# Slot table of a top-2 expert layer built by one-hot products instead of a scatter and a read back

### What is the reference?

```python
def hierarchical_moe(h, w_rg, b_rg, w_rexp, b_rexp, w1, w3, w2):   # T = 1024 tokens, TOP_K = 2, 32 experts
    g_logits = (xf @ w_rg + b_rg).astype(jnp.float32)
    g_sel = jnp.argmax(g_logits, axis=-1)
    ...
    top_v, top_i = lax.top_k(e_in, TOP_K)
    e_w = jax.nn.softmax(top_v, axis=-1) * g_w[:, None]
    e_idx = g_sel[:, None].astype(jnp.int32) * EXPERTS_PER_GROUP + top_i.astype(jnp.int32)
    ...
    def expert_block(args):
        tok, e = args
        xb = xpad[tok]
        hb = jax.nn.silu(xb @ w1[e]) * (xb @ w3[e])
        return hb @ w2[e]
    ...
    y = jnp.zeros((T + 1, D), jnp.float32).at[row_tok].add(
        yb.reshape(NP, D).astype(jnp.float32) * row_w[:, None])

def reference(...):
    ...
        h = h + mix @ w_out[i]
        h = h + hierarchical_moe(rms_norm(h, ln2[i]), w_rg[i], b_rg[i], w_rexp[i], b_rexp[i],
                                 w1[i], w3[i], w2[i])
        h = h + jax.nn.sigmoid(h @ w_pg[i] + b_pg[i]) * (p[i] @ w_ple[i])
```

### What does the change do?

The 128 slots of each expert are now computed on chip. For each token tile and each of the two choices, VectorE builds a one-hot matrix of the rank (token x slot) and a mask of the expert scaled with the token's number less 2048 (token x expert); TensorE multiplies them (`slot_tokens`) into a slot x expert table, and VectorE adds the tiles' tables to a sum that starts at 2048, the mark of an empty slot. The scatters to DRAM stay for the overflow loop, and their wait moves to that loop. The load back and its transpose go.

```diff
--- before.py
+++ after.py
@@ -1258,14 +1258,19 @@
 
         from_, to_ = t2(E).bitcast(u32), t2(E).bitcast(u32)
         idf, idg = small[:, 1040:1072], t2(E)
-        tokrow = small[:, 1072:1200]
+        slot_row = R1[:, 11296:11424]
+        tok_sum = R1[:, 11424:11456]
+        tokneg = R1[:, 11456:11472].rearrange("p (c t) -> p c t", c=2)
+        rank2 = R1[:, 11472:11474]
+        onehot = [sgv[:, 256 + c * P:256 + (c + 1) * P] for c in range(2)]
+        tokmask = small[:, 1072:1200].rearrange("p (u c e) -> p u c e", u=2, c=2)
         tab = small[:, 1200:1232].bitcast(i32)
         cnt, nov, cum = [small[:, a:a + E] for a in (1232, 1264, 1296)]
         ej, bj, jj = [small[:, a:a + OVER] for a in (1328, 1344, 1360)]
         more_signals("d", tuple("x_loaded%d" % t for t in range(NT)) + (
             "mixT_hi", "p_loaded", "wple_loaded", "pT_psum", "pT", "ple_psum", "ple", "wr_loaded", "const", "tok_zero", "s_tr",
             "mix_ss", "mix_rms", "mixn", "mix_tr", "mixT", "h0_psum", "h_psum", "h0", "h", "h_ss", "h_rms", "ln2b_loaded", "ple_stored0", "ple_stored1", "hn",
-            "xf_stored0", "xf_stored1", "hn_tr", "hnT", "lg_psum", "lg", "mask", "rank_psum", "dest", "tok_stored", "tok_loaded", "tok_tr", "pT_stored",
+            "xf_stored0", "xf_stored1", "hn_tr", "hnT", "lg_psum", "lg", "mask", "rank_psum", "dest", "tok_stored", "onehot", "tok_psum", "pT_stored",
             "idx", "gexp", "pool", "dve", "msum", "zero"), "d")
         for letter, names in (
                 ("e", ("dve", "xg_loaded0", "xg_loaded1", "xT_psum", "xT_hi", "xT_lo", "up_psum", "silu", "act", "actT_psum", "actT_hi",
@@ -1336,6 +1341,7 @@
             load_w13(sp, 2, 0)
             load_w13(sp, 2, 1)
             sp.wait_ge(s["didx"], 1)
+            sp.wait_ge(s["dtok_zero"], 16)
             load_w2(sp, 2)
 
         def d_pool(pool):
@@ -1349,6 +1355,9 @@
             pool.iota(e_grp, pattern=[[1, EG], [0, EPG]], base=0, channel_multiplier=0, allow_small_or_imprecise_dtypes=True)
             pool.iota(e_base, pattern=[[S, E]], base=0, channel_multiplier=0, allow_small_or_imprecise_dtypes=True)
             pool.iota(tokid, pattern=[[S, 2], [P, NT]], base=0, channel_multiplier=1, allow_small_or_imprecise_dtypes=True)
+            pool.iota(slot_row, pattern=[[1, P]], base=0, channel_multiplier=0, allow_small_or_imprecise_dtypes=True)
+            pool.iota(tokneg, pattern=[[S, 2], [P, NT]], base=-2 * S, channel_multiplier=1, allow_small_or_imprecise_dtypes=True)
+            pool.memset(tok_sum, float(2 * S))
             pool.iota(jj, pattern=[[1, OVER]], base=0, channel_multiplier=0, allow_small_or_imprecise_dtypes=True)
             pool.memset(lg, NEG)
             pool.memset(msum, 0.0)
@@ -1361,7 +1370,6 @@
                     pool.wait_ge(s["ddest"], t + 1)
                     pool.indirect_dma_start(tok_d, bass.IndirectOffsetOnAxis(ap=dest[:, t, c:c + 1], axis=0),
                                             tokid[:, c, t:t + 1], None).then_inc(s["dtok_stored"], 16)
-            pool.wait_ge(s["dtok_stored"], 16 * 2 * NT)
 
         def d_act(act):
             def mix_high(t):
@@ -1425,8 +1433,6 @@
             ple_out(1)
             high_w13(act, 0, 0)
             ple_out(2)
-            act.wait_ge(s["dtok_stored"], 16 * 2 * NT)
-            act.dma_start(tokrow[0:E, :], tok_d.rearrange("(e s) o -> e (s o)", e=E)[:, 0:P]).then_inc(s["dtok_loaded"], 16)
             high_w13(act, 0, 1)
             high_w2(act, 0)
             ple_out(3)
@@ -1460,6 +1466,8 @@
                     dve.wait_ge(s["dwr_loaded"], 64)
                     dve.wait_ge(s["dconst"], 1)
                 b = 7 if t < NT - 1 else 0
+                if t >= 1:
+                    lk(dve.tensor_tensor(tok_sum, tok_sum, PS[:, 7, 64:64 + E], ALU.add))
                 dve.tensor_tensor(lg[:, 0:EG], PS[:, b, 0:EG], rbias[:, 0:EG], ALU.add)
                 lk(dve.tensor_tensor(lg[:, 8:], PS[:, b, EG:EG + E], rbias[:, EG:], ALU.add))
                 lk(dve.max(g8, lg[:, 0:8]))
@@ -1479,17 +1487,24 @@
                 if t >= 1:
                     dve.wait_ge(s["drank_psum"], t)
                 link(dve, "dmask", dve.tensor_tensor(mm, o1, o2, ALU.add))
+                for c, m in enumerate((o1, o2)):
+                    dve.tensor_scalar(tokmask[:, t % 2, c, :], m, tokneg[:, c, t:t + 1], None, ALU.mult)
 
             def place(t):
 
                 dve.wait_ge(s["drank_psum"], t + 1)
+                link(dve, "dmsum", dve.tensor_tensor(msum, msum, mm, ALU.add))
                 lk(dve.tensor_tensor(rk_, PS[:, 2, 256:256 + E], e_base, ALU.add))
                 dve.tensor_tensor(o1, o1, rk_, ALU.mult)
                 lk(dve.tensor_tensor(o2, o2, rk_, ALU.mult))
                 dve.tensor_reduce(slots_f[:, t, 0:1], o1, AX.X, ALU.add)
                 lk(dve.tensor_reduce(slots_f[:, t, 1:2], o2, AX.X, ALU.add))
+                lk(dve.scalar_tensor_tensor(rank2, i12, float(-S), slots_f[:, t, :], ALU.mult, ALU.add))
+                if t >= 1:
+                    dve.wait_ge(s["dtok_psum"], t)
+                dve.tensor_scalar(onehot[0], slot_row, rank2[:, 0:1], None, ALU.is_equal)
+                dve.tensor_scalar(onehot[1], slot_row, rank2[:, 1:2], None, ALU.is_equal).then_inc(s["donehot"], 1)
                 dve.tensor_copy(dest[:, t, :], slots_f[:, t, :]).then_inc(s["ddest"], 1)
-                link(dve, "dmsum", dve.tensor_tensor(msum, msum, mm, ALU.add))
 
             dve.wait_ge(s["dmix_rms"], 3)
             lk(dve.reciprocal(stat[:, 22:23], stat[:, 8:9]))
@@ -1533,8 +1548,8 @@
             lk(dve.reciprocal(wts[:, :, 0], gsum))
             lk(dve.tensor_tensor(wts[:, :, 1], wts[:, :, 0], vdiff, ALU.mult))
             low_w13(dve, 0, 0)
-            dve.wait_ge(s["dtok_tr"], 1)
-            lk(dve.tensor_copy(idf, PS[:, 0, 64:64 + E]))
+            dve.wait_ge(s["dtok_psum"], NT)
+            lk(dve.tensor_tensor(idf, tok_sum, PS[:, 0, 64:64 + E], ALU.add))
             lk(dve.tensor_scalar(idg, idf, float(S), -float(S), ALU.is_ge, ALU.mult))
             lk(dve.tensor_tensor(idg, idg, idf, ALU.add))
             dve.tensor_copy(from_, idg)
@@ -1581,6 +1596,14 @@
                 for k in range(KD):
                     last = pe.matmul(PS[:, 7 if t < NT - 1 else 0, 0:EG + E], hnT[t % 2][:, k * P:(k + 1) * P], wr[:, k, :], start=k == 0, stop=k == KD - 1)
                 last.then_inc(s["dlg_psum"], 1)
+
+            def slot_tokens(t):
+
+                pe.wait_ge(s["donehot"], t + 1)
+                for c in range(2):
+                    last = pe.matmul(PS[:, 7 if t < NT - 1 else 0, 64:64 + E], onehot[c], tokmask[:, t % 2, c, :],
+                                     start=c == 0, stop=c == 1)
+                last.then_inc(s["dtok_psum"], 1)
 
             def ranks(t):
 
@@ -1665,6 +1688,11 @@
                 if t >= 1:
                     if t == 1:
                         pe.wait_ge(s["dwr_loaded"], 64)
+                    if 2 <= t < NT:
+                        slot_tokens(t - 2)
+                    if t == NT:
+                        ranks(NT - 2)
+                        slot_tokens(NT - 2)
                     logits(t - 1)
                 if t + 2 < NT:
                     flip_s(t + 2)
@@ -1673,15 +1701,12 @@
                 if t == NT - 1:
                     flip_p(1)
                 if t == NT:
-                    ranks(NT - 2)
                     embed(1)
                     ranks(NT - 1)
             embed(2)
-            pe.wait_ge(s["ddest"], NT)
+            slot_tokens(NT - 1)
             pe.wait_ge(s["dmsum"], NT)
             pe.matmul(PS[:, 7, 128:128 + E], ones, msum, start=True, stop=True)
-            pe.wait_ge(s["dtok_loaded"], 16)
-            pe.transpose(PS[:, 0, 64:64 + E], tokrow[0:E, :], ident[0:E, 0:E]).then_inc(s["dtok_tr"], 1)
             embed(3)
 
         xg = [R1[:, 8192:9216], R1[:, 9216:10240]]
@@ -1974,6 +1999,7 @@
                 sp.wait_ge(s["oy_stored"], j * 16 + 16)
             sp.wait_ge(s["etab"], 1)
             sp.wait_ge(s["ey_stored"], 16 * E)
+            sp.wait_ge(s["dtok_stored"], 16 * 2 * NT)
             few(sp, step)
 
         def o_pool(pool):
```

### What did one profiled run look like?

The page is one execution under the profiler, slowest core; times in us unless marked ns, Lnnn a source line. Parts: engine busy times, 40 slices in busy tenths (PEclk is TensorE's granted clock), DMA queues, the critical chain, the costliest instruction groups (busy, mean ns, idle before and its releaser), DMA issues.

```text
span 1135.7 us, 13523 instructions
## 1 busy us (share of the span) xinstructions
PE 1020.3 (90%) x4782; PEld 741.3 (65%) x4782; DVE 694.9 (61%) x1111; ACT 506.2 (45%) x727; POOL 311.8 (27%) x496
## 2 busy tenths in 40 slices
PE   7999999987998998688999959999999899997997
PEld 4555555544776766656777727887777777755885
DVE  0222222245778777774676548888887888864563
ACT  1332323234333334253221237887877788761111
POOL 0123333341739994100011021222222232210000
PEclk9999999997999999899999969999999999998999
DMA  9000000001000002772001867999999999664521
GB/s 352 31 24 23 24 24 5 5 5 20 16 23 1 1 2 69 193 215 93 38 19 38 295 220 245 362 374 366 359 351 354 349 365 370 268 262 184 189 89 56
DMA packets 72172, 178.28 MB, mean 157 GB/s; under 512 B 22707, under 2 KB 30966, under 8 KB 72086
## 3 DMA queue, kind: packets, MB, share of 16 engines
q1 hardware_dynamic: 55376, 155.47, 38.3%
q0 software_dynamic: 9776, 16.94, 4.0%
q10 hardware_dynamic: 6950, 4.98, 1.7%
HBM read 162.46 MB, written 31.07 MB: 170 GB/s over the span
## 4 chain that ended last, share of the span: by engine, by line
PE 34%; DMA 13%; DVE 6%; ACT 3%; issue 3%; POOL 1%; ACTq 0%; SPq 0%; POOLq 0%; DVEq 0%
DMA R<-in_w_dram 7%; PE PS L1887 4%; PE PS L1889 4%; PE PS L1888 4%; PE PS L2142 3%; PE PS L2144 3%; PE PS L2143 3%; DMA RQKV<-in_w_dram 3%; PE PS L1613 2%; PE PS L1614 2%; PE PS L1615 2%; PE PS L1882 1%; PE PS L1582 1%; DMA y_scratch<-R,sm 1%; DVE R_r L1822 1%
## 5 line engine op out<-in xcount | busy, mean ns | idle before, releaser
L460 PE MATMUL PS<-R 128*128 128x480 f32 x336 | 138.9, 566 | 0.0
L1757 POOL DMA_INDIRECT y_scratch<-R,sm x32 | 49.4, 1543 | 233.0 <-ACT R L1774 225.0
L460 PEld LDWEIGHTS PS<-R 128*128 128x128 f32 x336 | 62.7, 190 | 65.8 <-issue 65.8
L747 ACT ACTIVATE R<-PS,small 128x128 f32<-128x128 f32 (+7 forms) x64 | 47.4, 740 | 113.6 <-DVE small L765 102.2
L817 PE MATMUL PS<-RQKV 96*128 96x512 f32 (+3 forms) x192 | 74.5, 498 | 2.1 <-PEq L80 2.1
L842 PE MATMUL PS<-RQKV,R 128*128 128x128 f32 x576 | 75.2, 276 | 1.2 <-DVE R L793 1.2
L1889 PE MATMUL PS<-R_r 128*128 128x512 f32 x192 | 75.7, 394 | 0.0
L1889 PE MATMUL PS<-RQKV_r,R_r 128*128 128x512 f32 x192 | 75.1, 391 | 0.0
L842 PEld LDWEIGHTS PS<-RQKV,R 128*128 128x128 f32 x576 | 69.6, 192 | 1.5 <-issue 1.4
L190 POOL TENSOR_TENSOR R<-R,small 128x768 f32<-128x768 f32 x15 | 27.1, 1809 | 150.1 <-DVE R L399 149.5
L1888 PE MATMUL PS<-RQKV_r 128*128 128x512 f32 x168 | 65.6, 391 | 0.0
(11 more groups left out here) (429 smaller groups left out, 2512.6 us busy)
## 6 DMA issues: line engine op xcount, KB each, us to landing
RQKV<-in_w_dram SPq DMA_DIRECT2D x84, 512.0 KB, 7.2
R<-in_w_dram SPq DMA_DIRECT2D x44, 512.0 KB, 6.6
RQKV<-in_w_dram SPq DMA_DIRECT2D x21, 1024.0 KB, 14.8
R<-in_w_dram SPq DMA_DIRECT2D x11, 1024.0 KB, 15.2
R<-in_x_dram SPq DMA_DIRECT2D x16, 512.0 KB, 6.0
RQKV<-y_scratch SPq DMA_DIRECT2D x16, 512.0 KB, 5.7
R<-in_w_in_dram SPq DMA_DIRECT2D x8, 720.0 KB, 10.9
R<-in_w_out_dram SPq DMA_DIRECT2D x4, 1024.0 KB, 8.3
```

What stands on the lines that cost most here:

```text
L460: last = pe.matmul(zp[c], xT[t % 2][:, k * P:(k + 1) * P], win[:, k, c * ZC:(c + 1) * ZC], start=k == 0, stop=k == KD - 1)
L1757: pool.indirect_dma_start(y_d, bass.IndirectOffsetOnAxis(ap=to_[:, e - 2:e - 1], axis=0), yb[e % 2], None, bounds_check=2 * S - 1, oob_is_ ...
```

### How long did it take before?

| | before |
|---|---|
| median of 3 runs | 1139.77 us (1136.9 to 1141.89) |
| profiled execution | 1137.45 us |
| span of its profile | 1135.7 us |
| PE (matmul) busy | 1020.3 us, 90% |
| DVE busy | 694.9 us, 61% |
| ACT busy | 506.2 us, 45% |
| POOL busy | 311.8 us, 27% |
| 16 scatters into the table (L1362, POOL) | 15.5 us busy |
| DMA, mean over the span | 157 GB/s |

### What did the forecast say?

It took the VectorE (DVE) chain, not TensorE alone, to set the tile loop's pace. From 1139.8 us, plus 12.6 for the loop, minus 8.5 for the experts' sooner start, it forecast 1144 us, range 1135 to 1151.

### What happened to the run time?

New time over old: 1.0112, so slower.

| | before | after |
|---|---|---|
| median | 1140.83 us (4 runs, 1136.9 to 1142.34) | 1152.93 us (4 runs, 1147.38 to 1157.72) |
| ratio of the times | | 1.0112, 95% interval 1.0075 to 1.0149 |
| profiled execution | 1137.45 us | 1155.2 us |
| span of its profile | 1135.7 us | 1153.2 us |
| PE busy | 1020.3 us | 1035.5 us |

The change made the kernel 12.1 us slower. The two traces can be cut at four marks that both kernels have: the residual add of tile 0 and of tile 7 in the tile loop, the first transposes of the experts, and the end.

The account below looks back on a forecast made before the run.

Parts of the forecast that it names:

- The loop: Tile loop: new work on the VectorE chain that sets the pace costs 2.1 us for each of six passes, 12.6 us.
- 1.6 us for the product: Tile loop: the new product waits for the one-hots in front of the logits, which start about 1.6 us later.
- 0.5 us for the add and the masks: Tile loop: the add to the table's sum and two scaled masks lengthen VectorE's route by 0.5 us a pass.
- The start of the experts: End of router stage: without the 9.59 us wait for the table, first transposes come 7 to 10 us sooner, say 8.5.
- nothing behind the start of the experts takes the difference back: Expert stage to the end: it starts later by the net difference, and nothing behind it recovers that.

Follow-up runs that it names:

- the repeat: The changed kernel run once more, unaltered, against the kernel before: 1154.82 us against 1139.94, ratio 1.0108.

### Why the prediction missed the time

The forecast was 1144 us, between 1135 and 1151, from 12.6 us lost in the tile loop and 8.5 us won at its end. Measured were 1152.93 us, against 1140.83 for before: 12.1 us more, and outside the range. The direction was forecast, but the largest chance (0.44) stood on a time within 0.5% of before, and it was 1.1%.

**The main cause.** The change puts work on the chain of waits between TensorE and VectorE that sets the pace of the tile loop: a pass rose from 16.65 to 18.95 us, seven passes from 118.0 to 130.7 us. Most of it comes from the place of this work and not from its amount. With the product and its add moved from in front of the logits to in front of the next rank products a pass took 17.54 us and the kernel 1.0027 times before; with the two masks also moved off that chain 17.21 us and 0.9997 times before, with all of the work still done. So 1.74 of the 2.30 us were the place, and 0.56 us stay.

**The loop, forecast at 2.1 us for each of six passes, 12.6 us: right in the mechanism.** The forecast had the product wait for the one-hots in front of the logits, and the masks lengthen VectorE's route to the residual add, and both were seen. It took 1.6 us for the product, and moving it with its add gave back 1.41; it took 0.5 us for the add and the masks, and moving the masks gave back 0.33. That the sum agrees to 0.1 us is partly luck: it was 2.2 to 2.4 us in five passes and 1.3 us in the first and last together, and three other profiles of the same loop have 13.5, 14.2 and 17.0 us over that of before, where TensorE's granted clock was lower.

**The start of the experts, forecast 7 to 10 us sooner, say 8.5: this step failed.** It was 4.1 us, and 3.1 us in a second profile of the changed kernel. The first gather of token rows was indeed issued 6.6 us sooner after the loop. But it landed 8.1 and 9.2 us after its issue, where it was 5.3 us before. The forecast named this gather among what is left, behind the scatters in its queue, but gave its longer landing no term. Of the 2.8 us more, 0.8 are GpSimd's issue (2.96 us instead of 2.19), which in every profile ended 0.9 us after VectorE's split of the weights that it ran beside; the other 2.0 us come behind it, with the DMA engines busy for 0.94 of the stretch ahead of the gather, where it was 0.03. The scatters are not what fills them: without the scatters the landing was still 6.9 us. With the weights of the third expert held back it was 7.2 us, 2.97 of them the issue. How the rest divides between the stores, the other weights and what else is on the way was not settled. The Trainium skill, page "DMA: Bandwidth & Descriptors", section "Anatomy of one DMA — SWDGE (gpsimd) path", gives about 2.0 us plus the bytes over 436 GB/s; for a gather of 512 KB that would be an estimate of 3.2 us. The traces here have 5.3 to 10.1 us from issue to landing, and they decide.

**That nothing behind the start of the experts takes the difference back: right.** From the first transposes to the end it was 456.7 us before and 457.0 after.

**What the forecast didn't have.** Loop, end of stage and experts make +8.9 us in the traces, and the medians differ by 12.1, 3.2 us more. The profiled execution of the changed kernel was 8.5 us late at the loop already, in stages that the change does not touch, with the granted clock lower than before in two places. A second profile was 7.5 us late, the profiles of five other kernels 0.6 to 3.2 us. The unprofiled executions have no trace, but each has a mean granted clock. Of eight executions of the changed kernel the three at 0.966 took 1147.4, 1147.7 and 1150.7 us, and the five at 0.956 to 0.962 took 1154.8 to 1157.7 us. Before, executions at 0.966 and 0.967 on the chip of the repeat took 1137.4 to 1142.9 us. So the missing microseconds go with a lower clock. In which stages it was lower, and whether the change brings it about, stays open. A kernel of the same loop without the scatters didn't have the low clock in the attention and was still 1.0112 times before.

The time left the range by the two together. With 4.1 us for the start of the experts the forecast would have been 1148.3 us, and with 8.5 us and the 3.2 us added it would have been 1147.1 us, both inside; with both it is 1151.5. The rest of the way to 1152.9 is the median of before, 1.1 us higher with a fourth run, and the 0.3 us of the experts.

### What carries over to other kernels?

Before adding work to a loop that is bound by two engines waiting for each other, find in its timeline which stretch of each engine lies between two waits, and put the work elsewhere: here the same instructions cost 2.3 us a pass in one place and 0.56 us in another. An engine with 5.5 us of idle time in a pass is no sign that work on it is free. And when a wait is taken away ahead of a transfer, price the transfer at its new moment: issued 6.6 us sooner it took 2.8 us longer, and landed 3.8 us sooner. Look also at what the issuing engine and its neighbours do at that moment: the issue of a gather on GpSimd took 1.0 us where VectorE was not in a long operation at its start, and up to 3.1 us where it was.

### What was unexpected of the hardware?

GpSimd's issue of an indirect DMA ended here only after a long operation of VectorE that was already running. In the seven profiles with scatters the last scatter into the table took 0.95 or 0.96 us where it began ahead of VectorE's split of the weights (128x2048, 2.29 us), and 2.55 to 2.81 us where it began inside it. The first gather began inside one in all eight profiles, took 2.19 to 3.12 us, and ended 0.92 or 0.93 us after it. No run moves the split away from the issue to test this.

TensorE's granted clock fell in more passes of the changed loop than before. In the profile of before it was 1.00 in the six passes after the first, in which TensorE stood up to 1.4 us at a time. Over the same six passes it was 0.97, 0.96, 0.93 and 0.90 in four profiles of the loop with 18.95 us a pass, in which TensorE stands twice a pass, for 1.1 and 1.7 us, and 0.98 and 1.00 in the two with the product moved. In the second profile of the changed kernel two passes had 0.85 and 0.84, a mean of stretches at its two levels (1.2 and 2.4 GHz), and took 19.75 and 19.85 us instead of 18.93:

```profile
584.89:603.82 18.93, 16.50 (x92) 13.42 (x90) 12.25 (x44) 4.43 (x12) 1.92 (x2) 1.00 0.07 28
603.82:623.57 19.75, 17.83 (x87) 15.23 (x88) 12.27 (x43) 4.43 (x12) 1.91 (x2) 0.85 0.07 27
623.57:643.42 19.85, 18.75 (x90) 15.69 (x90) 12.36 (x44) 2.47 (x4) 1.92 (x2) 0.84 0.07 28
```

A pass at 0.91 was no longer than one at 1.00 (both 18.95 us in the first profile). The lower clock fell into its end there, and took up TensorE's wait for the residual add, which was 0.16 us behind it and 1.73 us behind the other:

```profile
588.09 0.47 PE L1636 MATMUL PS<-RQKV_r 128*128 128x512 f32 x1 [0.16 <-DVE R L1530]
```

That the added waits are what lets the clock fall was not tested by itself; if they are, they cost about 0.9 us more in some passes of some executions.
